# A mixer's branch and output weights split on Pool instead of VectorE

## The diff under test

All 30 chunks of a mixer now count as POOL's. The low parts of the first two branch chunks are then made in quarters at the end of the woven part, where the loop over the chunks already reached them. The other six are made whole, one ahead of each pair of sums in the first four turns, and two after them. DVE makes no low parts for a mixer.

```diff
         def on_pool(c):
 
-            return any(m <= c < m + 22 for m in mixer_at)
+            return any(m <= c < m + 30 for m in mixer_at)
...
+            def tail_part(L):
+
+                for pr in range(6):
+                    c = mixer_at[L] + 24 + pr
+                    low(c).then_inc(*w_low_pool.up(c))
+                    for g in (2 * pr, 2 * pr + 1) if pr < 4 else ():
+                        pool.wait_ge(*tail.dve.at(("gated", L, g, 0)))
+                        pool.e.tensor_tensor(gate[:, g, :], gate[:, g, :], gate[:, 8 + g, :], ALU.add).then_inc(
+                            *tail.pool.up(("y", L, g)))
+
...
             for L in range(2):
                 first_low(L)
                 mixer(L)
-                for g in range(KT):
-                    pool.wait_ge(*tail.dve.at(("gated", L, g, 0)))
-                    pool.e.tensor_tensor(gate[:, g, :], gate[:, g, :], gate[:, 8 + g, :], ALU.add).then_inc(
-                        *tail.pool.up(("y", L, g)))
+                tail_part(L)
```

## What the kernel has to compute

```python
def hybrid_mixer(n, w_in, ..., w_branch_a, w_branch_b, w_gate, b_gate, w_out, ...):
    proj = n @ w_in
    ...
    o_a = gated_deltanet(...)
    o_b = dsa_attention(...)
    gates = jax.nn.sigmoid(n @ w_gate + b_gate).reshape(Bsz, T, 2, D)
    y = gates[:, :, 0] * (o_a @ w_branch_a) + gates[:, :, 1] * (o_b @ w_branch_b)
    return y @ w_out
```

## Baseline

| | before |
|---|---|
| median of 3 runs | 2516.53 us (2513.07 to 2517.49) |
| the profiled execution, its own time | 2514.0 us |
| the profiled execution, its span | 2512.2 us |
| PE busy | 2312.1 us, 92% of the span |
| DVE busy | 1672.2 us, 67% |
| ACT busy | 1308.8 us, 52% |
| POOL busy | 292.8 us, 12% |
| PE's share of the chain that ended last | 84% |

### Its profile

One profiled execution on the slowest core, in us unless ns is written; L12 is line 12 of the kernel. 1 busy time (PEld: TensorE's weight loads), 2 busy tenths in 40 slices (PEclk: granted clock), 3 DMA queues, 4 the chain that ended last, 5 costly groups with the idle time before them and its releaser, 6 DMA issues.

```text
span 2512.2 us, 35546 instructions
## 1 busy us (share of the span) xinstructions
PE 2312.1 (92%) x15008; PEld 2072.6 (83%) x15008; DVE 1672.2 (67%) x2250; ACT 1308.8 (52%) x1610; POOL 292.8 (12%) x240
## 2 busy tenths in 40 slices
PE   6789989859999999999998789898999789898999
PEld 6679979557888888888886679688999779788999
DVE  5655544548888898898897465745774465746773
ACT  4454444537777776776776543444443543444442
POOL 0100000200000000000002234330000433330000
PEclk9899999979999999999999889899999889999999
DMA  7225544128999999999997212234545212244544
GB/s 253 84 101 185 165 154 153 33 68 313 350 342 347 364 342 332 362 346 330 359 351 281 68 51 67 68 118 137 183 149 192 96 51 68 67 134 136 180 149 140
DMA packets 162374, 481.77 MB, mean 192 GB/s; under 512 B 8993, under 2 KB 102305, under 8 KB 130977
## 3 DMA queue, kind: packets, MB, share of 16 engines
q1 hardware_dynamic: 162208, 479.43, 54.7%
HBM read 478.35 MB, written 1.05 MB: 191 GB/s over the span
## 4 chain that ended last, share of the span: by engine, by line
PE 84%; DVE 9%; ACT 4%; issue 1%; POOL 1%; SPq 1%; DMA 0%; DVEq 0%; ACTq 0%; POOLq 0%
PE pb L474 82%; PE pb L482 2%; DVE rX L1808 1%; DVE TM L1814 1%; DVE W L1808 1%; DVE W L1799 1%; ACT wH L1251 1%; DVE rX L1799 1%; DVE sm L1941 0%; DVE sm L2557 0%; DVE nL L1799 0%; ACT hX L1248 0%; ACT mX L1248 0%; DVE TM L1799 0%; DVE mX L1799 0%
## 5 line engine op out<-in xcount | busy, mean ns | idle before, releaser
L1799 DVE TENSOR_TENSOR ringL<-ring,wH 128x2048 fp32r<-128x2048 f32 (+1 forms) x423 | 935.1, 2212 | 374.6 <-ACT wH L1251 374.3
L1251 ACT ACTIVATE wH<-ring 128x2048 fp32r<-128x2048 f32 (+1 forms) x467 | 866.1, 1857 | 470.9 <-PE pb L474 445.3
L474 PE MATMUL pb<-nH,wH 128*128 128x272 f32 (+1 forms) x2056 | 617.8, 300 | 29.3 <-DVE nL L1799 29.3
L474 PE MATMUL pb<-nH,ringL 128*128 128x272 f32 (+1 forms) x2056 | 599.2, 291 | 0.0
L474 PE MATMUL pb<-nL,wH 128*128 128x272 f32 (+1 forms) x2056 | 598.6, 291 | 0.0
L474 PEld LDWEIGHTS pb<-nH,wH 128*128 128x128 f32 x2056 | 400.1, 195 | 40.8 <-issue 38.6
L474 PEld LDWEIGHTS pb<-nL,wH 128*128 128x128 f32 x2056 | 399.5, 194 | 2.0
L474 PEld LDWEIGHTS pb<-nH,ringL 128*128 128x128 f32 x2056 | 399.7, 194 | 0.0
L2674 POOL TENSOR_TENSOR ringL<-ring,wH 128x512 fp32r<-128x512 f32 (+1 forms) x158 | 220.5, 1421 | 1433.8 <-ACT wH L1251 1433.8
L474 PE MATMUL pb<-wH,xgH 128*128 128x512 f32 x704 | 285.0, 405 | 4.8 <-DVE ringL L1799 4.8
L474 PE MATMUL pb<-wH,xgL 128*128 128x512 f32 x704 | 280.9, 399 | 0.0
(11 more groups left out here) (276 smaller groups left out, 3284.3 us busy)
## 6 DMA issues: line engine op xcount, KB each, us to landing
ring<-w_exp_in SPq DMA_DIRECT2D x176, 1024.0 KB, 4.9
ring<-w_exp_out SPq DMA_DIRECT2D x88, 1024.0 KB, 5.0
ring<-w_up SPq DMA_DIRECT2D x44, 1024.0 KB, 4.9
ring<-w_in SPq DMA_DIRECT2D x28, 1024.0 KB, 5.0
ring<-w_ffn_in SPq DMA_DIRECT2D x22, 1024.0 KB, 4.9
ring<-w_down SPq DMA_DIRECT2D x32, 704.0 KB, 4.1
ring<-w_out SPq DMA_DIRECT2D x16, 1024.0 KB, 5.3
ring<-w_gate SPq DMA_DIRECT2D x16, 1024.0 KB, 5.4
```

What stands on the lines that cost most here:

```text
L474: return pe.e.matmul(out, lhsT, rhs, start=start, stop=stop, **kw)
L1251: return act.e.activation(out, x, ACT.Copy, **kw)
L1799: return dve.e.tensor_tensor(out, x, y, op)
```

## Timing with the edit

Slower: a run takes 0.57% more time than it did.

| | before | after |
|---|---|---|
| median, runs of both taken together (11 each) | 2518.62 us (2513.07 to 2522.85) | 2535.68 us (2523.43 to 2539.37) |
| ratio after / before | | 1.0057, 95% interval 1.0042 to 1.0073 |
| the profiled execution, its span | 2512.2 us | 2533.9 us |
| first tail: start of the branch products to the start of the last update of `hX` | 49.61 us | 56.72 us |
| second tail, the same | 50.05 us | 57.57 us |

The account below looks back on a forecast made before the run. PE was taken to bound the tails; POOL's last sum, 1.91 us later against 0.16 us of slack, makes PE wait some 1.75 us a tail. Two layers: 2516.5 + 3.5 = 2520 us, range 2517 to 2524.

Parts of the forecast that it names:

- taking the low parts off DVE shortens nothing: In the tails, DVE's low parts are ready some 8 us before PE takes them, so removing them gains nothing.
- the last sums of a tail become late: POOL's last sum in a tail ends at 1717.66 instead of 1715.75 us, 1.91 us later, delaying the split of y.
- PE waits for them in two pieces: In each tail PE should wait some 1.75 us in total, in two pieces; two layers make 3.5 us.
- the forecast's queue on POOL: In the tails, POOL's low parts and sums line up: 6.39 us a turn, while PE needs about 6 a branch chunk.
- POOL then works without a pause: From a tail's second turn, POOL runs low part and sums three times over without idling: 3 x 6.39 = 19.17 us.
- The clock: After new waits in the tails, PE's matmuls might take 0.43 instead of 0.29 us, about 1.3 us lost; time near 2523.

## Afterwards

### Why the kernel became slower, and why the prediction missed it

The forecast was 3.5 us slower, 2520 us; the kernel became some 14 us slower, and its two tails 14.6 us longer. The main cause: while POOL makes a whole low part, which reads two tiles from SBUF for 4.6 to 4.8 us, DVE's split of `y` (the subtraction that writes `yL`), which also reads two tiles from SBUF, stands still. Three of the eight splits of a tail take 4.5 to 4.7 us instead of 0.43. In DVE's program the gated products that POOL's next sums need stand right behind that split. So POOL's own low part delays POOL's own sums, and a turn (one low part and one pair of sums) takes 7.36 us where PE needs about 6. In the first tail PE is idle for 4.2 us for late tiles of `y`, which puts it 4.6 us behind, and its clock, granted at half for over 5 us after that (0.50 to 0.52), costs 2.5 us more. Three of the eight low parts that the change moved in a mixer are made between POOL's sums. With these three left out, and fills of the same 4.7 us that only write in their place, the splits took 0.43 to 0.53 us and the two tails grew by 2.4 us in all instead of 14.6. With the split moved behind the products, on DVE, and POOL's program left alone, they grew by 4.8 us. With these three low parts back on DVE and the other five left on POOL, the tails were as before (49.98 and 50.08 against 49.61 and 50.05 us).

The Trainium skill states this in "SBUF — State Buffer", section "Who interferes with whom": a VectorE instruction with two SBUF inputs contends with a GpSimd instruction that reads SBUF, not with one that only writes it. The section "SBUF: two separate sides" of this page of the Trainium skill adds that the one that starts first holds the pair of ports that the two share for its whole instruction. The traces agree with both, as far as times can show it: a split took 4.58 us beside a whole low part, 1.25 us beside a quarter of one and 0.43 us beside fills, a gated product with one input in PSUM took 0.44 us beside a whole one, and a pair of POOL's sums took 1.92 instead of 1.51 us where a split came first.

Point by point:

- That taking the low parts off DVE shortens nothing was right, as far as the runs show. With five of the eight on POOL and the three between the sums back on DVE, the kernel stood at 0.9985 of before, with an interval that includes 1 (0.9968 to 1.0002), and the tails were as before.
- That the last sums of a tail become late, and PE waits for them in two pieces, came true: the trace shows two waits, 2.25 and 1.91 us, where it forecast 1.75 us in all. That there were two is in part luck, since the cause was mostly another: with the fills, which leave only the forecast's queue on POOL, PE waited once in each tail, for 0.45 and 0.63 us.
- The step that failed is "POOL then works without a pause", at 4.88 + 1.51 = 6.39 us a turn. It took durations from rows in which no whole low part of POOL ran beside a split of `y`, and treated POOL and DVE as free of each other. POOL did pause, 1.07 to 1.43 us ahead of the sums of a turn, for products that stood behind a blocked split. Without that coupling the size is about right: with the fills a turn took 6.11 us and the tails were 1.4 and 1.0 us longer, where 1.75 us each was forecast. With the split behind the products POOL ran without a pause at 6.44 us a turn, and each tail was 2.4 us longer; that 6.44 lies so near 6.39 is luck, since it is made of a shorter low part (4.6 us) and a longer pair of sums (1.92 us), which a split held up.
- The clock was named as the way to a clear loss, at 1.3 us a tail and about 2523 us. It came, and larger: 2.5 us in the first tail, where the granted clock stood at 0.50 to 0.52 for over 5 us after the two waits. In the first tail of the two kernels in which PE's waits stayed short (1.1 us in three pieces with the split moved, 0.45 us with the fills) it stayed at 1.00 in that place, and most of the loss was gone.

Within the 14.6 us the shares are not independent: the half clock follows from the waits, and the waits from the blocked splits. What was not tried is the changed order on DVE without any POOL work, so what the moved split itself adds to the 4.8 us is not separated from the rest. The fills put POOL's queue alone at 2.4 us. The three pairs of sums that were each 0.41 us longer in the first tail with the split moved would come to about 1.2 us a tail, near the 1.2 us a tail that is left; this is an estimate from these rows, not a test.

### What to carry to other kernels

Before work moves from DVE to POOL, list DVE's instructions with two SBUF inputs that will run beside it, and look at what stands behind them in DVE's order: a blocked one delays all of it, also instructions that would not have been blocked themselves. An idle engine's time is free only if its neighbours' durations do not change; where they may, take them from rows in which both run at once. If the work has to go there, put the instructions that POOL or PE waits for ahead of those that can be blocked, which took the added time of the two tails from 14.6 to 4.8 us here. To cut POOL's work into shorter instructions helped less: with quarters the tails were still 4.9 and 4.6 us longer than before.

### What the runs showed of the hardware

- A DVE subtraction of 128x272 with two SBUF inputs took 4.5 to 4.7 us beside a POOL subtraction of 4.6 to 4.8 us that reads SBUF, 1.25 to 1.52 us beside quarters of it, and 0.43 to 0.53 us beside fills of up to 1.8 us that write the same buffer. POOL was in turn lengthened: by 0.44 us for four quarters, and by 0.41 us for a pair of sums (1.92 instead of 1.51 us) in the kernel with the split moved.
- PE's granted clock fell to half (0.50 to 0.52) after waits of 2.25 and 1.91 us with three matmuls between them, and after a single wait of 2.88 us; after one of 0.45 us it stayed at 1.00. In the kernel with the two waits the matmuls were back at 0.29 us 5.4 us after PE had resumed.
